# A mixture-of-experts stage in a two-layer transformer kernel: earlier one-hots and coefficients

### What does this kernel compute?

```python
PEER_HEADS, PEER_NKEYS, PEER_TOPK = 8, 128, 16

def block(xb):
    q = (xb @ w_q).reshape(PEER_BLOCK, PEER_HEADS, 2, PEER_DHALF)
    s = jnp.einsum('thpd,hpkd->thpk', q, subkeys).astype(jnp.float32)
    s1, i1 = lax.top_k(s[:, :, 0], PEER_TOPK)
    s2, i2 = lax.top_k(s[:, :, 1], PEER_TOPK)
    ...
    top, pos = lax.top_k(cand, PEER_TOPK)
    idx = jnp.take_along_axis(cidx, pos, axis=-1)
    g = jax.nn.softmax(top, axis=-1)
    ue, ve = u[idx], v[idx]
    act = jax.nn.gelu(jnp.einsum('td,thkd->thk', xb, ue).astype(jnp.float32), approximate=False)
    return jnp.einsum('thk,thkd->td', (g * act).astype(xb.dtype), ve)
```

### What does the change do?

VectorE and GpSimd issue the one-hots of a group at the loop step five half tiles before its `spread_step` (before: one on VectorE, three on GpSimd); there are still two buffers of one-hots (`HOTS = 2`). In the `v` pass the coefficients of tile j are issued at the second half of tile j-2 (before: at the first half of tile j-1) on GpSimd, VectorE and ScalarE, and stand there ahead of the split of the same step. ScalarE's wait on TensorE for the coefficient buffer is unchanged in the text: tile j-2 must be through.

```diff
@@ -700,6 +700,8 @@
 COPIES = P // SPARSE
 ROWS = 2
 POOL_HOTS = 2
+HOTS = 2
+LEAD = 5
 
 
 def peer_experts(nc, W, name, layer, x, route, h, gate, const, keys_dram, acts_dram, u_rows, v_rows, x_hi, x_lo, x_at):
@@ -748,9 +750,9 @@
         picked = before_G("picked", [P, 3, HC])
 
         spread_at = [-(-nc.sbuf_base // 32) * 32]
-        first = S.sb("first", [P, 2, GROUP, P])
-        second = S.sb("second", [P, 2, GROUP, P])
-        spread_end = spread_at[0] + 4 * 4 * GROUP * P
+        first = S.sb("first", [P, HOTS, GROUP, P])
+        second = S.sb("second", [P, HOTS, GROUP, P])
+        spread_end = spread_at[0] + 4 * 2 * HOTS * GROUP * P
         weight = over(spread_at, spread_end, "weight", [P, 2, DENSE])
         coef_hi = over(spread_at, spread_end, "coef_hi", [P, 2, DENSE], F32R)
         coef_lo = over(spread_at, spread_end, "coef_lo", [P, 2, DENSE], F32R)
@@ -943,13 +945,13 @@
             def one_hots(g):
                 if g == 0:
                     dve.wait_ge(routed, 2)
-                if g >= 2:
-                    dve.wait_ge(multiplied, g - 1)
+                if g >= HOTS:
+                    dve.wait_ge(multiplied, g - HOTS + 1)
                 lo = SPARSE + g * GROUP
                 for t in range(POOL_HOTS, GROUP):
-                    dve.tensor_scalar(first[:, g % 2, t, :], iota, route[:, 0, lo + t:lo + t + 1],
+                    dve.tensor_scalar(first[:, g % HOTS, t, :], iota, route[:, 0, lo + t:lo + t + 1],
                                       route[:, 2, lo + t:lo + t + 1], ALU.is_equal, ALU.mult)
-                dve.tensor_tensor(second[:, g % 2, :, :], iota.unsqueeze(1).to_broadcast([P, GROUP, P]),
+                dve.tensor_tensor(second[:, g % HOTS, :, :], iota.unsqueeze(1).to_broadcast([P, GROUP, P]),
                                   route[:, 1, lo:lo + GROUP].unsqueeze(2).to_broadcast([P, GROUP, P]),
                                   ALU.is_equal).then_inc(second_done, 1)
 
@@ -992,7 +994,7 @@
                 if busy and m >= 8:
                     busy = next(pieces, "done") != "done"
                 rows_until(m)
-                while not busy and done_groups[0] < groups and spread_step(done_groups[0]) <= m + 1:
+                while not busy and done_groups[0] < groups and spread_step(done_groups[0]) <= m + LEAD:
                     one_hots(done_groups[0])
                     done_groups[0] += 1
             assert not busy and done_groups[0] == groups
@@ -1003,9 +1005,10 @@
                                   ALU.subtract).then_inc(weighted, 1)
 
             coef(0)
+            coef(1)
             for m in range(2 * NKEYS):
-                if m % 2 == 0 and m // 2 + 1 < NKEYS:
-                    coef(m // 2 + 1)
+                if m % 2 == 1 and m // 2 + 2 < NKEYS:
+                    coef(m // 2 + 2)
                 W.next_lo(dve, 2 * v0 + m)
                 rows_until(2 * front + m)
             assert done_rows[0] == 2 * NG
@@ -1066,11 +1069,11 @@
             def one_hots(g):
                 if g == 0:
                     pool.wait_ge(routed, 2)
-                if g >= 2:
-                    pool.wait_ge(multiplied, g - 1)
+                if g >= HOTS:
+                    pool.wait_ge(multiplied, g - HOTS + 1)
                 for t in range(POOL_HOTS):
                     lo = SPARSE + g * GROUP + t
-                    last = pool.tensor_scalar(first[:, g % 2, t, :], iota, route[:, 0, lo:lo + 1], route[:, 2, lo:lo + 1],
+                    last = pool.tensor_scalar(first[:, g % HOTS, t, :], iota, route[:, 0, lo:lo + 1], route[:, 2, lo:lo + 1],
                                               ALU.is_equal, ALU.mult)
                 last.then_inc(first_done, 1)
 
@@ -1097,13 +1100,14 @@
                     gather(queued)
                     queued += 1
                 if m < 2 * front:
-                    for g in spread_steps.get(m + 3, ()):
+                    for g in spread_steps.get(m + LEAD, ()):
                         one_hots(g)
                     continue
                 if m == 2 * front:
                     weigh(0)
-                j = (m - 2 * front) // 2 + 1
-                if m % 2 == 0 and j < NKEYS:
+                    weigh(1)
+                j = (m - 2 * front) // 2 + 2
+                if m % 2 == 1 and j < NKEYS:
                     weigh(j)
             assert queued == 2 * NG
 
@@ -1140,7 +1144,7 @@
                 if g >= 2:
                     pe.wait_ge(spread_out, g - 1)
                 for t in range(GROUP):
-                    last = pe.matmul(product[:, g % 2, t * P:(t + 1) * P], first[:, g % 2, t, :], second[:, g % 2, t, :],
+                    last = pe.matmul(product[:, g % 2, t * P:(t + 1) * P], first[:, g % HOTS, t, :], second[:, g % HOTS, t, :],
                                      start=True, stop=True)
                 last.then_inc(multiplied, 1)
 
```

### What does the profiler show before the change?

How to read it: one execution, slowest core, us unless ns; L and a number is a source line. 1 busy time by engine, 2 the same in 40 slices (tenths; PEclk the granted TensorE clock), 3 DMA queues, 4 the chain that set the end, 5 groups by cost and what they waited for, 6 DMA issues and landing times. The chain is left out here.

```text
span 5712.2 us, 91248 instructions
## 1 busy us (share of the span) xinstructions
PE 4780.1 (84%) x35718; PEld 4492.4 (79%) x35718; DVE 3278.9 (57%) x5726; ACT 2317.6 (41%) x3890; POOL 984.1 (17%) x945
## 2 busy tenths in 40 slices
PE   8868987799898779977698779978888897987896
PEld 5547977788797778876598768878877896976896
DVE  6564865466587546653488545654546554536554
ACT  6323533344453334433254324433445343335343
POOL 0000024344102534420002534420000000000000
PEclk9988999899999989998699989999979998987998
DMA  8402764477576447742167447754422453530452
GB/s 292 143 23 93 245 195 148 160 259 262 178 234 207 150 150 259 262 164 72 52 209 248 144 134 253 262 193 153 152 92 83 140 184 109 174 133 21 150 174 101
DMA packets 293104, 950.64 MB, mean 166 GB/s; under 512 B 32592, under 2 KB 84880, under 8 KB 292038
## 3 DMA queue, kind: packets, MB, share of 16 engines
q1 hardware_dynamic: 264070, 841.59, 44.5%
q0 software_dynamic: 28032, 100.82, 5.0%
q10 hardware_dynamic: 576, 2.39, 0.1%
HBM read 899.40 MB, written 45.13 MB: 165 GB/s over the span
## 5 line engine op out<-in xcount | busy, mean ns | idle before, releaser
L150 DVE TENSOR_TENSOR weight_lo<-weight_ring,weight_hi 128x1024 fp32r<-128x1024 f32 x1420 | 1760.5, 1240 | 2048.4 <-ACT weight_hi L145 2045.4
L145 ACT ACTIVATE weight_hi<-weight_ring 128x1024 fp32r<-128x1024 f32 x1420 | 1504.5, 1060 | 2865.5 <-issue 1782.4
L177 PE MATMUL ffn_gu<-second_x_hi,weight_hi 128*128 128x256 f32 x1408 | 399.7, 284 | 37.6 <-PEq L209 37.6
L177 PE MATMUL ffn_gu<-second_x_lo,weight_hi 128*128 128x256 f32 x1408 | 398.9, 283 | 0.0
L177 PE MATMUL ffn_gu<-second_x_hi,weight_lo 128*128 128x256 f32 x1408 | 398.8, 283 | 0.0
L177 PE MATMUL peer00e_dot<-peer_xh,weight_hi 128*128 128x224 f32 (+1 forms) x1152 | 334.4, 290 | 9.5 <-DVE weight_lo L150 5.6
L177 PE MATMUL peer01e_dot<-peer_xh,weight_hi 128*128 128x224 f32 (+1 forms) x1152 | 332.7, 289 | 8.7 <-DVE weight_lo L150 6.1
L177 PE MATMUL peer10e_dot<-peer_xh,weight_hi 128*128 128x224 f32 (+1 forms) x1152 | 332.7, 289 | 8.0 <-DVE weight_lo L150 6.6
L177 PE MATMUL peer00e_dot<-peer_xl,weight_hi 128*128 128x224 f32 (+1 forms) x1152 | 326.3, 283 | 0.0
L177 PE MATMUL peer00e_dot<-peer_xh,weight_lo 128*128 128x224 f32 (+1 forms) x1152 | 326.2, 283 | 0.0
L177 PE MATMUL peer10e_dot<-peer_xl,weight_hi 128*128 128x224 f32 (+1 forms) x1152 | 324.6, 282 | 0.0
(11 more groups left out here) (681 smaller groups left out, 14181.1 us busy)
## 6 DMA issues: line engine op xcount, KB each, us to landing
weight_ring<-in_peer_tiles SPq DMA_DIRECT2D x768, 512.0 KB
weight_ring<-in_w_tiles SPq DMA_DIRECT2D x652, 512.0 KB
peer_acts<-peer00e_gelu SPq DMA_DIRECT2D x64, 224.0 KB
peer00e_act_in<-peer_acts SPq DMA_DIRECT2D x64, 224.0 KB
peer_acts<-peer01e_gelu SPq DMA_DIRECT2D x64, 224.0 KB
peer01e_act_in<-peer_acts SPq DMA_DIRECT2D x64, 224.0 KB
peer_acts<-peer10e_gelu SPq DMA_DIRECT2D x64, 224.0 KB
peer10e_act_in<-peer_acts SPq DMA_DIRECT2D x64, 224.0 KB
```

Of the source, the lines that this page charges most:

```text
L145: act.activation(self.tile_of(self.hi, g), self.ring[:, g % RING, :], ACT.Copy).then_inc(self.hi_done, 2)
L150: dve.tensor_tensor(self.tile_of(self.lo, g), self.ring[:, g % RING, :], self.tile_of(self.hi, g).bitcast(F32), ALU.subtract).then_inc(sel ...
L177: last = pe.matmul(out, lhsT, rhs, start=start and i == 0, stop=stop and i == len(passes) - 1, **more)
```

### How fast was the old version?

| what | before |
|---|---|
| time, median of 3 runs | 5716.7 us (5707.66 to 5717.98) |
| profiled execution: its time, its span | 5714.17 us, 5712.2 us |
| TensorE busy, share of the span | 4780.1 us, 84% |
| VectorE busy | 3278.9 us, 57% |
| ScalarE busy | 2317.6 us, 41% |
| GpSimd busy | 984.1 us, 17% |
| granted TensorE clock, mean | 0.918 |

### What happened to the run time?

Faster: a run takes 8.2% less time than it did.

The kernel takes 5246.0 us after the change (median; 5244.35 to 5255.51), against 5717.3 us before (median of four runs; the 5716.7 us of the forecast is that of the first three): ratio 0.9178, interval 0.9156 to 0.9199, or 471 us less. The forecast was 5335 us with a range from 5270 to 5470: the direction was right, the gain was larger than the range allowed.

What follows compares the result with a forecast made beforehand. TensorE was to set the pace once one-hots precede the weight split: 97 us saved in the one-hot stretch plus 32 us in the v pass, 129 a stage, 387 for three; 5716.7 - 387 = about 5335 us, range 5270 to 5470.

Steps and rivals of the forecast that it cites:

- order of causes: One-hot stretch: VectorE writes one-hots behind a weight split that waits for TensorE, so TensorE stands idle 2.35 us.
- the wait for coefficients: V pass: coefficients come two tiles ahead, about 2.65 us before need, so the 32 us waited for coef_lo nearly vanish.
- the allowance for left-over waits: One-hot stretch: 20 us added to 185 us for waits on GpSimd, whose one-hots stand behind row gathers.
- a little left over: Whole kernel: unspecified remainder in rounding 5716.7 - 387 to about 5335 us.
- That TensorE would set the pace: One-hot stretch: VectorE's one-hots ready 5 to 6 us before need, leaving TensorE's 136 us of matmuls plus 49 us of groups.
- The clock: One-hot stretch: the saving of 97 us counts on a granted clock near 1.00, against 0.90 before.
- The case for a slower kernel: VectorE blocks on the one-hot buffer ahead of the split, TensorE waits for weights: about 5765 us; slower given 0.03.

### Why the gain was larger than forecast

**The main cause.** In three stages VectorE's order put a small piece of work that TensorE needed next (one-hots, coefficients) behind a weight split that TensorE needed only tiles later, and that split could start only when TensorE had finished a tile. With the one-hots alone moved forward the kernel took 5378.2 us (ratio 0.9418), with the coefficients alone 5575.1 us (0.9763), with both 5246.0 us (0.9178). The gains add up: over the three stages the one-hot stretches became 322 us shorter (302 to 195 us in the first) and the v passes 133 us (393 to 348 us in the first).

That it was VectorE's one-hots, and not GpSimd's, that TensorE waited for can be read from the trace before: in all 45 groups of the first stage that waited over 0.2 us, VectorE's last instruction ended 0.1 us before the group started, and GpSimd's had ended at least 2.4 us earlier. For the group that starts at 908.10, VectorE ends at 908.00 and GpSimd at 897.62:

```profile
896.04 1.58 POOL L1073 TENSOR_SCALAR peer00e_first<-const_sb,peer_route 128x128 f32<-128x128 f32 x2 [1.18 <-PE peer00e_product L1143]
...
907.31 0.69 DVE L952 TENSOR_TENSOR peer00e_second<-const_sb,peer_route 128x512 f32<-128x512 f32 x1
908.10 1.13 PE L1143 MATMUL peer00e_product<-peer00e_second,peer00e_first 128*128 128x128 f32 x8 [2.35 <-issue]
```

**What the forecast missed.** Its order of causes held; two terms were too cautious. It had 97 us a stage for the one-hots and 32 us for the coefficients, 387 us in all. Of the 89 us by which its 5335 us was too high, 37 us are the wait for coefficients, 31 us the allowance for left-over waits, and 5 us were added as "a little left over". The other 16 us lie outside the two stretches, where it expected nothing; that is within the spread of single runs (5707.7 to 5730.6 us before).

**That TensorE would set the pace: right.** The forecast added up what TensorE has to do in the one-hot stretch: 1229 matmuls of 0.111 us and 56 groups of 0.88 us, 185 us at full clock. It takes 195 us now, and in a window of 196 us around it TensorE is busy 190 us.

**The allowance for left-over waits: too large.** The forecast put 20 us on top of the 185 for GpSimd's one-hots, which stand behind row gathers. The trace after has 5.4 us of such waits; the stretch takes only 10 us more than the 185 in all, so the saving is 107 us, not 97.

Waits of TensorE in the one-hot stretch and the v pass of the first stage, before the change (us in total, times, longest):

```profile
PE peer00e_product L1143 <- issue: 70.9, 40, 3.5
PE peer00e_acc L177 <- DVE peer00e_coef_lo L1002: 32.1, 52, 9.3
...
PE peer00e_product L1143 <- POOL peer00e_first L1073: 5.2, 3, 2.4
```

and after:

```profile
PE peer00e_acc L177 <- DVE peer00e_coef_lo L1004: 9.2, 1, 9.2
...
PE peer00e_product L1147 <- POOL peer00e_first L1076: 5.4, 6, 1.5
```

The row "issue" and, in the trace before, the row of GpSimd's `first` are the waits for VectorE's one-hots; they are gone, and the 5.4 us after are waits for GpSimd.

**The clock: a second price of the waits, rightly counted on.** The waits are not the whole of the 107 us. From the starts of TensorE's records, waits inside the stretch fell by 78 us. Another 26 us are matmuls and groups that ran at a lower clock: before the change 173 weight matmuls started 0.2 us or more after the one before them, where 0.11 us is ordinary, and after it none did. The last 3 us are that a group after a wait takes 0.88 us, and one without a wait 0.82. A run shows that the clock is an effect of the waits and a cost of its own: with the coefficients early, the one-hots late as before and 496 matmuls a stage added into the waits, the clock of the stretch rose from 0.90 to 0.99, the stretch fell from 301.3 to 285.5 us and the kernel from 5575.1 to 5520.9 us. The forecast counted on this by reckoning the stretch at full clock; that step held. The trace before shows it side by side, as runs of some eight late groups alternate with runs of groups nearly in time (two windows of 20 us):

```profile
909.00:929.00 20.00, 13.37 (x91) 12.88 (x90) 8.24 (x15) 5.37 (x9) 5.74 (x7) 0.83 0.40 119
929.00:949.00 20.00, 18.46 (x161) 18.17 (x162) 11.67 (x21) 8.98 (x15) 13.55 (x11) 1.00 0.57 179
```

Where TensorE stands idle 2.5 us or more before each group the clock is 0.83 of full, a mix of 1.2 and 2.4 GHz; where the waits are short it is 1.00. The Trainium skill (TensorE: Matmul & The Clock Gate, "HAM oscillation") describes a kernel in which every wait for a DMA lets the clock fall, so that the next burst begins at 1.2 GHz; this trace agrees in part, with 0.83 against 1.00, but of the 22 groups here that waited over 2 us only 10 then took longer than 1.0 us (0.88 at full clock).

**The wait for coefficients: mis-sized, the step that failed most.** The forecast took the gain of the v pass from one row, the 32.1 us that TensorE's matmuls waited for coef_lo. The pass became 44.6 us shorter, although 9.2 of the 32.1 us lie ahead of its first matmul and stayed: the row gave 23 us for what was worth 45. The row undercounts, because matmul records overlap: a record lasts 0.27 us and the next one starts after 0.11. One wait of the trace before:

```profile
1301.36 0.19 PEld L177 LDWEIGHTS peer00e_acc<-peer00e_coef_hi,weight_lo 128*128 128x128 f32 x1
1301.44 0.38 DVE L1002 TENSOR_TENSOR peer00e_coef_lo<-peer00e_weight,peer00e_coef_hi 128x224 fp32r<-128x224 f32 x1
1301.46 0.28 PE L177 MATMUL peer00e_acc<-peer00e_coef_hi,weight_lo 128*128 128x224 f32 x1
...
1301.88 0.19 PEld L177 LDWEIGHTS peer00e_acc<-peer00e_coef_hi,weight_hi 128*128 128x128 f32 x1 [0.33 <-DVE peer00e_coef_lo L1002]
1301.88 0.37 PE L177 MATMUL peer00e_acc<-peer00e_coef_hi,weight_hi 128*128 128x224 f32 x1
```

At the ordinary distance the weight load would have started at 1301.47; it started at 1301.88: 0.41 us lost. The weight-load row shows 0.33 of it as idle, the matmuls' only 1301.88 - 1301.74 = 0.14, and a wait under 0.16 us (0.27 - 0.11) the matmuls' row doesn't show at all. The waits of the weight loads (PEld) in the v pass, before and after:

```profile
PEld peer00e_acc L177 <- DVE peer00e_coef_lo L1002: 39.7, 74, 1.4
```

```profile
PEld peer00e_acc L177 <- DVE peer00e_coef_lo L1004: 0.7, 3, 0.3
```

39.7 - 0.7 us and 0.08 us hidden in each of 74 waits make 45 us, what the pass gained. Counted from the starts of the pass's matmuls, the time beyond the ordinary distance (where that is over 0.15 us) fell from 50.3 to 5.6 us, again 45. That the coefficients alone are worth all of it is shown by the run with them alone, whose v pass took 348.0 us, against 392.9 before the change. Sized as the one-hot stretch was, the pass would have come to 3072 x 0.111 = 341 us, nearer to the 348 measured than 393 - 32 = 361. The Trainium skill (Perfetto Trace Analysis, "Identifying the Most-Contended Engine") calls matmul busy time a bad measure of how close TensorE is to its limit, since the instructions are pipelined, and goes by the achieved arithmetic rate and the busy share of the weight loads instead. The trace agrees, as far as waits go: 23 us by matmuls, 39 us by weight loads, 45 us in the time.

**What "two tiles ahead" did.** On VectorE and ScalarE the change amounts to one place in the order: the coefficients of tile j change places with the split of tile j+1. With that place given back on VectorE alone the v pass took 408.8 us (kernel 5431.9 us, one run), more than before, although the coefficients' high part was early. Whether VectorE's place alone would have been enough, with ScalarE and GpSimd as before, was not run.

**Why five half tiles.** With VectorE's one-hots two half tiles ahead and GpSimd's five, the kernel took 5261.4 us in one run and the stretch 198.3 us, against 194.9 with five on both: two on VectorE are nearly enough. A distance of three or four was not tried, nor GpSimd's distance by itself.

**The case for a slower kernel.** The forecast's strongest counter-case was that VectorE would block on the one-hot buffer, so that the splits behind it came late and starved TensorE. VectorE does block (31 us, 23 times, in the one-hot stretch of the first stage), but TensorE's wait for weight_lo in the u pass is 5.6 us before and after; the split buffers hold three tiles.

### What carries over to other kernels?

On an engine that works through its program in order, put the small piece that the bottleneck engine needs next ahead of the large one that it needs later, above all when the large one itself waits for the bottleneck; here one place in VectorE's order brought nearly everything in the one-hot stretch, and giving one back in the v pass took away more than its gain. Size a stage by what its bottleneck has to do at full clock (185 us forecast, 195 measured), rather than by the idle time that a row of pipelined matmuls shows; the weight loads' row comes closer. Where waits hold the granted clock under 1.00, as in the one-hot stretch here (0.90), they have a second price that disappears with them.

### What did the runs show of the hardware?

Work added to TensorE in its waits made the kernel shorter: with 496 matmuls more in each stage the granted clock of the stretch rose from 0.90 to 0.99 and the kernel took 54 us less.

GpSimd's one-hots became slower. Its lines before and after (ns min/median/max):

```profile
L1073 POOL TENSOR_SCALAR peer00e_first<-const_sb,peer_route x112: 782/797/2793, 785.7 to 1080.4; 128x128 f32<-128x128 f32 x112
```

```profile
L1076 POOL TENSOR_SCALAR peer00e_first<-const_sb,peer_route x112: 783/1038/3582, 780.3 to 974.0; 128x128 f32<-128x128 f32 x112
```

The median went from 797 to 1038 ns and GpSimd's time in the stretch from 133 to 180 us, while VectorE's larger one-hot instruction kept its median of 680 ns. Before the change VectorE was idle during 65 of GpSimd's 112 one-hot instructions of the first stage, and none of these took over 808 ns; after it, this was so for 8. In both traces those that VectorE worked beside for more than half of their time had a median of 1.5 us (38 before, 82 after). The Trainium skill (SBUF — State Buffer, "SBUF: two separate sides") says that the two engines share a pair of ports, which goes to one of them for a whole instruction and blocks the other; on VectorE's side it names instructions that read two inputs from SBUF, or run in a mode that uses both ports. That would fit, but no run here isolates it. It costs TensorE little: 5.4 us of waits.
